# A 1-layer streaming encoder on one core: the MLP's first product as seven block products for pairs of unit blocks and two token thirds, with half weight pieces and a new first strip

## What was changed

The kernel after has the same inputs, outputs and number format. It differs in these parts.

1. **Seven block products.** In groups 1 to 7 the first product is done for pairs of unit blocks, two pairs a group. Channels are halved (blocks 0 to 3, and 4 to 7). For thirds 0 and 1 the product is a 2 x 2 by 2 x 2 block product (two unit blocks, two channel halves, two thirds), done with seven products of blocks in place of eight, of sums of weights and sums of tokens (Winograd's form). Third 2 is done plainly, four half products into two banks. Names in the code: `a`, `b`, `c`, `f` are banks of the seven products, `g` and `h` those of the third 2. A half product is 4 x 3 = 12 multiplications (`half_steps`).
2. **Weight sums.** Weights come as 512 KB loads that hold two unit blocks by one channel half; they are cast and subtracted in half pieces of 512 columns (`half_hi`, `half_lo`, five slots in turn). Four sums of weights per pair are made by VectorE in place in `w_raw` (`weight_sum1` to `weight_sum4`).
3. **Token sums.** Four sums of tokens are needed, each over four blocks: `x_sums` makes three of them per block while group 0's up steps run (six instructions of VectorE for each of four blocks), `x_sums_last` the fourth and the splits during group 0's down steps. They lie in memory of earlier stages, and in third 1 of `xh` and `xl`, which is no longer read by then; the sums kept for later are read by all 14 pairs.
4. **Product sums.** VectorE adds the seven products out of the banks into `product_sum`, `product_sum_more` and `relu`, and squares.
5. **Order of thirds.** The second product takes third 2 first (`LAST_THIRDS`), in groups 1 to 7. Output tiles leave in the order 6, 7, 8, 3, 4, 5, 0, 1, 2 (`Y_ORDER`).
6. **First strip.** SP's loads of rows and weights alternate for four tiles; ScalarE casts units in another order; TensorE turns tile 1 before it starts tile 0 and does 30 extra turns of the identity (`warm`), 10, 6 and 14 of them, into a bank that is not read.

Group 0's first product stays as it was. Loops of ScalarE, VectorE and SP over groups 1 to 6 become written-out code, as TensorE's was.

The diff, cut to the parts spoken of (SP's loads; TensorE's start and its pair; ScalarE's start; VectorE's start, sums, pair and group 0):

```diff
+    def half_unit(n):
+
+        g, x = half_place(n)
+        if x >= 16:
+            return U_MLP + 8 * g + 4 + (x - 16) // 2, x % 2
+        return U_MLP + 8 * g + 2 * (x // 8) + (0, 0, 1, 0, 0, 0, 1, 1)[x % 8], (0, 1, 0, 1, 0, 0, 1, 0)[x % 8]
+
...
@@ -591,16 +716,10 @@
             for j in js:
                 load_unit(sp, strip_unit(s, j), win[:, 2 * j:2 * j + 2, c:c + 512])
 
-        load_xrows(0)
-        strip_units(0, (0,))
-        load_xrows(1)
-        strip_units(0, (1,))
-        for i in range(2, 5):
+        for i in range(4):
             load_xrows(i)
-        strip_units(0, (2,))
-        load_xrows(5)
-        strip_units(0, (3,))
-        for i in range(6, NT):
+            strip_units(0, (i,))
...
+
+        def warm(count):
+
+            for _ in range(count):
+                nc.tensor.transpose(ps[:, 0:P], ident[:], ident[:])
+
+        warm(10)
         turn_rows_pe(pe, 0)
-        pe.wait_ge(g1_rd, 1)
-        for i in range(2):
-            pe.wait_ge(a_lo, 2 * i + 1)
-            strip_step(pe, 0, i, range(0, 4))
-            turn_rows_pe(pe, i + 1)
-        for i in range(2):
-            pe.wait_ge(a_lo, 2 * i + 2)
-            strip_step(pe, 0, i, range(4, KC))
+        warm(6)
+        turn_rows_pe(pe, 1)
+        warm(14)
+        pe.wait_ge(a_lo, 1)
+        strip_step(pe, 0, 0, range(0, 4))
+        turn_rows_pe(pe, 2)
+        pe.wait_ge(a_lo, 3)
+        strip_step(pe, 0, 1, range(0, 4))
+        pe.wait_ge(a_lo, 2)
+        strip_step(pe, 0, 0, range(4, KC))
         turn_rows_pe(pe, 3)
+        pe.wait_ge(a_lo, 4)
+        strip_step(pe, 0, 1, range(4, KC))
...
+        def half_steps(out, n, hi, lo, start, stop):
+
+            a, b = half_cols(wh, n), half_cols(wl, n)
+            for k in range(4):
+                nc.tensor.matmul(out, b[:, k, :], hi(k), start=(start and k == 0), stop=False)
+                nc.tensor.matmul(out, a[:, k, :], lo(k), start=False, stop=False)
+                mm = nc.tensor.matmul(out, a[:, k, :], hi(k), start=False, stop=(stop and k == 3))
+            mm.then_inc(mm_done, 1)
...
+        def pair(g, p):
+
+            bk = PAIR_BANKS[g][p]
+            out = {x: pm[:, bk[x], 0:352] for x in bk}
+            n = half_no(g, 8 * p)
+
+            def bank_wait(i):
+                if p == 0:
+                    pe.wait_ge(bank_free, down_read(g - 1, 18 + i))
+                else:
+                    pe.wait_ge(bank_free, pair_read(g, 0, (1, 0, 6, 7, 2, 8)[i]))
+
+            pe.wait_ge(half_l, n + 1)
+            bank_wait(0)
+            x_steps(out["a"], n, 0, 0)
+            bank_wait(1)
+            x_steps(out["g"], n, 0, 2, stop=False)
+            pe.wait_ge(half_l, n + 2)
+            bank_wait(2)
+            x_steps(out["h"], n + 1, 0, 2, stop=False)
+            pe.wait_ge(half_l, n + 3)
+            x_steps(out["g"], n + 2, 4, 2, start=False)
+            bank_wait(3)
+            x_steps(out["f"], n + 2, 4, 0)
+            pe.wait_ge(half_l, n + 4)
+            if g == 1 and p == 0:
+                pe.wait_ge(t_lo, 16)
+            bank_wait(4)
+            x_steps(out["b"], n + 3, 0, 1)
+            pe.wait_ge(half_l, n + 5)
+            bank_wait(5)
+            half_steps(out["c"], n + 4, t3_hi, t3_lo, True, True)
+            pe.wait_ge(half_l, n + 6)
+            pe.wait_ge(u_relu, 13 + 6 * (g - 1) + 3 * p)
+            half_steps(out["a"], n + 5, t2_hi, t2_lo, True, True)
+            pe.wait_ge(half_l, n + 7)
+            x_steps(out["h"], n + 6, 4, 2, start=False)
+            pe.wait_ge(half_l, n + 8)
+            pe.wait_ge(bank_free, pair_read(g, p, 3))
+            x_steps(out["b"], n + 7, 4, 1)
...
         hi_rows_act(act, 0, 1)
-        split_hi(act, At(1), At(0))
 
         def tile_act(i):
             for g in range(2):
@@ -1212,11 +1444,14 @@
                 hi_rows_act(act, i, g)
 
         tile_act(1)
+        split_hi(act, At(2), At(0))
+        for g in range(2):
+            turn_rows_act(act, 2, g)
+        split_hi(act, At(3), At(0))
+        for g in range(2):
+            hi_rows_act(act, 2, g)
...
@@ -1463,12 +1760,15 @@
         gain_rows_dve(dve, 0, 1)
         split_lo(dve, At(0))
         lo_rows_dve(dve, 0, 0)
+        split_lo(dve, At(1))
         lo_rows_dve(dve, 0, 1)
-        split_lo(dve, At(1))
         tile_dve(1)
         split_lo(dve, At(2))
-        tile_dve(2)
+        for g in range(2):
+            gain_rows_dve(dve, 2, g)
         split_lo(dve, At(3))
+        for g in range(2):
+            lo_rows_dve(dve, 2, g)
         for i in range(3, NQ):
...
+        def x_sums(k):
+
+            one, two = (slice(c, c + w) for c, w in O3[:2])
+            nc.vector.tensor_tensor(tsum[:, k, :], xh[:, k, one], xl[:, k, one], ALU.add)
+            nc.vector.tensor_tensor(tsum[:, 4 + k, :], xh[:, 4 + k, two], xl[:, 4 + k, two], ALU.add)
+            link(dve, nc.vector.tensor_tensor(tsum[:, 8 + k, :], xh[:, k, two], xl[:, k, two], ALU.add), ch)
+            link(dve, nc.vector.tensor_tensor(tsum[:, k, :], tsum[:, 8 + k, :], tsum[:, k, :], ALU.subtract), ch)
+            nc.vector.tensor_tensor(tsum[:, 8 + k, :], tsum[:, 4 + k, :], tsum[:, 8 + k, :], ALU.subtract)
+            nc.vector.tensor_tensor(tsum[:, 4 + k, :], tsum[:, 4 + k, :], tsum[:, k, :], ALU.subtract).then_inc(t_sum, 1)
...
+        def weight_sum3(g, p):
+
+            n = half_no(g, 8 * p)
+            dve.wait_ge(half_l, n + 2)
+            nc.vector.tensor_tensor(half_raw(n), half_raw(n), half_raw(n + 1), ALU.subtract).then_inc(w_sum, 1)
...
+            b = {x: pm[:, bk[x], 0:352] for x in bk}
+            n = half_no(g, 8 * p)
+            f0, f1 = 2 * p, 2 * p + 1
+            relus = 12 + 6 * (g - 1) + 3 * p
+            us = 12 * g + 6 * p
+            if p:
+                half_lo(dve, n + 3)
+            half_lo(dve, n + 4)
+            weight_sum2(g, p)
+            weight_sum4(g, p)
+            half_lo(dve, n + 5)
+            half_lo(dve, n + 6)
+            dve.wait_ge(u_relu, relus + 2)
+            nc.vector.scalar_tensor_tensor(usq[:, 0, :], b["g"], 0.0, relu[:, 0, :], ALU.max, ALU.mult).then_inc(bank_free, 1)
+            u_low(us + 1, f0, 2, 0)
+            dve.wait_ge(mm_done, pair_done(g, p, 4))
+            nc.vector.tensor_tensor(relu[:, 1, :], psum[:], b["f"], ALU.add).then_inc(bank_free, 1)
+            dve.wait_ge(bank_free, pair_read(g, p, 1))
+            square_sum(1)
+            half_lo(dve, n + 7)
+            u_low(us + 2, f0, 0, 1)
+            half_lo(dve, n + 8)
+            half_lo(dve, n + 9)
+            if p == 0:
+                weight_sum3(g, 1)
+            dve.wait_ge(mm_done, pair_done(g, p, 7))
+            nc.vector.tensor_tensor(psum[:], psum[:], b["a"], ALU.add).then_inc(bank_free, 1)
+            dve.wait_ge(bank_free, pair_read(g, p, 2))
+            nc.vector.tensor_tensor(vsum[:], psum[:], b["b"], ALU.add).then_inc(bank_free, 1)
+            dve.wait_ge(bank_free, pair_read(g, p, 3))
+            nc.vector.tensor_tensor(relu[:, 0, :], vsum[:], b["c"], ALU.add).then_inc(bank_free, 1)
+            nc.vector.tensor_tensor(psum[:], psum[:], b["c"], ALU.add).then_inc(bank_free, 1)
+            dve.wait_ge(bank_free, pair_read(g, p, 5))
+            square_sum(0)
+            half_lo(dve, n + 10)
+            dve.wait_ge(u_relu, relus + 3)
+            nc.vector.scalar_tensor_tensor(usq[:, 1, :], b["h"], 0.0, relu[:, 1, :], ALU.max, ALU.mult).then_inc(bank_free, 1)
+            u_low(us + 3, f1, 1, 0)
+            u_low(us + 4, f1, 2, 1)
+            dve.wait_ge(mm_done, pair_done(g, p, 9))
+            nc.vector.tensor_tensor(relu[:, 0, :], vsum[:], b["b"], ALU.add).then_inc(bank_free, 1)
+            dve.wait_ge(bank_free, pair_read(g, p, 7))
+            square_sum(0)
+            if p == 0:
+                weight_sum1(g, 1)
+            dve.wait_ge(mm_done, pair_done(g, p, 10))
+            nc.vector.tensor_tensor(relu[:, 1, :], psum[:], b["c"], ALU.add).then_inc(bank_free, 1)
+            u_low(us + 5, f0, 1, 0)
+            dve.wait_ge(bank_free, pair_read(g, p, 8))
+            square_sum(1)
```

479 lines of the change are left out of this document (358 added, 121 removed).

## The computation

```python
def merge_and_mlp(h, ret_o, fox_o, ga, gb, w_ret_out, w_fox_out, w_o, norm2_g, w_ff1, w_ff2):
    m = jax.nn.sigmoid(ga) * (ret_o @ w_ret_out) + jax.nn.sigmoid(gb) * (fox_o @ w_fox_out)
    h = h + m @ w_o
    u = jax.nn.relu(rmsnorm(h, norm2_g) @ w_ff1)
    return h + (u * u) @ w_ff2
```

## Where the time went without the edit

| | before |
|---|---|
| median of 3 runs | 2152.92 us (2149.41 to 2153.62) |
| the profiled execution | 2148.19 us, span 2146.4 us |
| mean granted clock of TensorE | 0.999 of full speed |
| first strip, 0 to 34 us | TensorE busy 20.02 us |
| 34 to 1396 us (projections, retention, attention, output projection) | TensorE busy 1355.95 us |
| MLP and output, 1396 to 2147 us | TensorE busy 744.57, VectorE 294.06, ScalarE 162.09 us |

### Its profile

The page is one execution under the profiler, slowest core; times in us unless marked ns, Lnnn a source line. Parts: engine busy times, 40 slices in busy tenths (PEclk is TensorE's granted clock), DMA queues, the critical chain, the costliest instruction groups (busy, mean ns, idle before and its releaser), DMA issues.

```text
span 2146.4 us, 31092 instructions
## 1 busy us (share of the span) xinstructions
PE 2120.5 (99%) x12606; PEld 1984.2 (92%) x12606; DVE 1078.0 (50%) x2207; ACT 542.7 (25%) x1103; POOL 57.6 (3%) x102
## 2 busy tenths in 40 slices
PE   7999999999999999999999999999999999999998
PEld 6888888889999899999989999999999999999998
DVE  4564522276665666655665635763333333333343
ACT  4632200022222222231142314331221212122130
POOL 1000000000000000000000000000000000000000
PEclk9999999999999999999999999999999999999999
DMA  5222322334323244336344452111111111111112
GB/s 202 95 81 82 120 92 93 123 117 126 106 88 116 70 126 126 104 104 244 129 137 126 165 181 69 40 30 40 50 50 41 49 50 40 50 49 40 50 40 82
DMA packets 187219, 199.78 MB, mean 93 GB/s; under 512 B 9601, under 2 KB 156745, under 8 KB 187089
## 3 DMA queue, kind: packets, MB, share of 16 engines
q1 hardware_dynamic: 173728, 148.85, 22.6%
q0 software_dynamic: 13360, 49.05, 5.9%
HBM read 144.50 MB, written 53.37 MB: 92 GB/s over the span
## 4 chain that ended last, share of the span: by engine, by line
PE 95%; DVE 3%; ACT 1%; issue 1%; DMA 0%; SPq 0%; ACTq 0%; DVEq 0%
PE ps_mlp L317 38%; PE ps_dense L317 24%; PE ps_mlp L339 18%; PE ps_out L991 4%; PE ps_scores L960 3%; PE ps_turn L944 2%; PE ps_turn L937 1%; PE ps_scores L1036 1%; PE ps_scores L1042 1%; PE ps_scores L1041 1%; DVE w_lo L304 1%; PE ps_turn L942 0%; PE ps_turn L367 0%; PE ps_turn L1073 0%; DVE neg_max L1609 0%
## 5 line engine op out<-in xcount | busy, mean ns | idle before, releaser
L317 PE MATMUL ps_dense<-act_hi,w_lo 128*128 128x352 f32 (+2 forms) x1152 | 384.0, 333 | 0.2 <-DVE act_lo L380 0.2
L317 PE MATMUL ps_dense<-act_hi,w_hi 128*128 128x352 f32 (+2 forms) x1152 | 383.6, 333 | 0.0
L317 PE MATMUL ps_dense<-act_lo,w_hi 128*128 128x352 f32 (+2 forms) x1152 | 383.3, 333 | 0.0
L317 PE MATMUL ps_mlp<-act_hi,w_lo 128*128 128x352 f32 x864 | 280.8, 325 | 0.0
L317 PE MATMUL ps_mlp<-act_lo,w_hi 128*128 128x352 f32 x864 | 279.0, 323 | 0.0
L317 PE MATMUL ps_mlp<-act_hi,w_hi 128*128 128x352 f32 x864 | 278.5, 322 | 0.0
L293 ACT CAST w_hi<-w_raw 128x1024 fp32r<-128x1024 f32 x128 | 133.9, 1047 | 460.3 <-PE ps_mlp L317 283.2
L317 PE MATMUL ps_mlp<-u_hi,w_lo 128*128 128x352 f32 x768 | 248.1, 323 | 0.0
L317 PE MATMUL ps_mlp<-u_lo,w_hi 128*128 128x352 f32 x768 | 246.4, 321 | 0.0
L317 PE MATMUL ps_mlp<-u_hi,w_hi 128*128 128x352 f32 x768 | 246.1, 320 | 0.0
L317 PEld LDWEIGHTS ps_dense<-act_hi,w_hi 128*128 128x128 f32 x1152 | 216.9, 188 | 4.8 <-issue 1.6
(11 more groups left out here) (281 smaller groups left out, 3106.4 us busy)
## 6 DMA issues: line engine op xcount, KB each, us to landing
w_raw<-in_w_in SPq DMA_DIRECT2D x65, 512.0 KB, 4.4
w_raw<-in_w_ff SPq DMA_DIRECT2D x64, 512.0 KB, 4.0
gates<-stage POOLq DMA_DIRECT2D x24, 528.0 KB, 3.5
stage<-gates SPq DMA_DIRECT2D x16, 528.0 KB, 3.6
negc_rows<-neg_cumsum SPq DMA_DIRECT2D x8, 792.0 KB, 7.0
rotated<-stage POOLq DMA_DIRECT2D x8, 536.0 KB, 3.0
fox_out_T<-fox_stage POOLq DMA_DIRECT2D x8, 528.0 KB, 4.7
ret_gate_T<-gates SPq DMA_DIRECT2D x8, 528.0 KB, 4.7
```

The lines of the kernel that those rows point to most:

```text
L317: mm = nc.tensor.matmul(bank(n)[:, 0:w], lhs[:, k, m0:m0 + P], rhs[:, k, c:c + w], start=(x == 0), stop=(x == 3 * kc - 1))
```

## On the chip

The kernel now needs 1.5% less time.

| | before | the change |
|---|---|---|
| median | 2151.80 us (4 runs, 2149.41 to 2153.62) | 2117.32 us (4 runs, 2117.16 to 2120.93) |
| ratio to before | | 0.9845, 95% interval 0.9831 to 0.9860 |
| the profiled execution | 2148.19 us, span 2146.4 | 2117.43 us, span 2115.8 |
| tile 2 of the first strip begins | 33.53 us | 26.01 us |
| from there to the first product with u | 1407.1 us | 1409.8 us |

The four stretches in the lower half are differences of starts of TensorE's rows; their changes, -7.5, +2.7, -25.0 and -0.8, make up the 30.6 us between the two spans. TensorE's count of matrix instructions fell by 138: 168 multiplications fewer and the 30 turns.

What follows compares the result with a forecast made beforehand. TensorE, busy 99% of the span, was taken as the bound. Multiplications -26.9, group 0 +3.5, clock +1.7 and first strip -8.0 give -29.7 us: 2148.2 profiled becomes 2118.5, plus 4.7 to the median, 2123; range 2112 to 2135.

Steps and rivals of the forecast that it cites:

- Multiplications: In the 14 pairs of groups 1 to 7, 168 fewer multiplications of 0.160 us each save 26.9 us.
- Pairs at zero: In groups 1 to 7 VectorE's added work fits beside TensorE: zero cost, upper end 7 us.
- 0.55 us of slack: At the second product's start, u parts for the middle third are ready 0.55 us early, with the last third first.
- The rule on VectorE's pipe: If each VectorE instruction waited for an emptied pipe, a pair takes 18.2 us and the sum is 1 to 2 longer.
- Group 0: Token sums put VectorE behind: a 2.8 us TensorE wait, 3.5 us lost in all, plus 1.7 (or zero) of clock.
- The third piece: In group 0, the last u parts come about 0.7 us late once more.
- The first strip: Earlier weight casts bring TensorE to tile 2 at 25.2 us, not 33.5; 8.0 us taken as saved.
- I keep that distance: Last step: the profiled execution lies 4.7 us below the runs' median, so 2118.5 becomes 2123 us.
- the rivals: First strip gains nothing: 2131, chance 0.10; VectorE bounds the pairs: slower, 0.04; late weights in the groups: 2153, 0.02.
- One sign of being wrong: In the first strip, a wait for weights at 20 to 30 us would show the prediction wrong.

Runs made afterwards that it cites:

- e4: The change with the fourth set of group 0's token sums moved behind output block 2 of its second product; 2113.61 us, ratio 0.9827.
- e6: The change with three more linked VectorE sums in each pair, between the readings of banks a and b; 2133.92 us, ratio 0.9919.
- e7: The change with three more VectorE sums in each pair, ahead of the square of third 2; 2117.33 us, ratio 0.9848.
- e13: The change with one more VectorE sum in each pair, between the readings of banks a and b; 2118.40 us, ratio 0.9852.
- e8: The change with the second product of groups 1 to 6 in the order of thirds 0, 1, 2; 2143.75 us, ratio 0.9963.
- e5: The change with 18 turns of the identity put into TensorE's wait in group 0; 2117.00 us, ratio 0.9844.
- e3: The change without the 30 extra turns of the identity; 2117.35 us, ratio 0.9843.
- e1: The change with the first strip as before (loads, casts, turns; no extra turns); 2126.58 us, ratio 0.9883.
- e2: The kernel before with the new first strip alone, MLP as before; 2142.12 us, ratio 0.9957.

## Looking back

### Why the prediction held, and where it was off

- **Multiplications.** 26.9 us was forecast. From the first product with u to the last multiplication the profile has 25.0 less; the clock's 1.7 in the same stretch belongs to it, which makes 26.7. e4, which loses no clock there, has 26.3 less (668.1 for the 694.4 of before, 1440.6 to 2135.0). Right.
- **Pairs at zero.** No wait of TensorE in 14 pairs. The tightest place was named, with 0.4 us of slack. In the second pair of a group in the trace of the change VectorE ends the reading of bank b at 1697.85, and TensorE wants the bank at 1698.50:

```profile
1696.78 0.52 DVE L2315 TENSOR_TENSOR product_sum<-product_sum,ps_mlp 128x352 f32<-128x352 f32 x1 [0.52 <-PE ps_mlp L1281]
1697.33 0.52 DVE L2317 TENSOR_TENSOR product_sum_more<-product_sum,ps_mlp 128x352 f32<-128x352 f32 x1
1697.89 0.52 DVE L2319 TENSOR_TENSOR relu<-product_sum_more,ps_mlp 128x352 f32<-128x352 f32 x1
1698.32 0.51 DVE L2320 TENSOR_TENSOR product_sum<-product_sum,ps_mlp 128x352 f32<-128x352 f32 x1
```

  That is 0.65, or 0.5 without the 0.15 that the release takes; in the first pair, where VectorE comes to bank a from a weight sum and not from a wait, it is 0.40, the forecast figure. e6, e7 and e13 show that this place and not the sum of work decides. That the last third's place at the front makes the second product fit was argued from 0.55 us of slack; e8 shows what the other order costs.
- **The rule on VectorE's pipe.** The Trainium skill (VectorE: DVE Perf Modes, section The DRAIN you can't avoid) would have each of the six token sums start when the one ahead is done. They start 0.43, 0.44, 0.55, 0.56 and 0.44 us apart with 0.52 each: the independent ones overlap, the linked ones don't, as read in the earlier trace rows. So the trace differs from the rule as the prediction used it. The section itself has an exception that the prediction left out, that a next instruction which is not held starts earlier, and the rows agree with that.
- **Group 0.** 2.8 us of wait was forecast, 2.69 came; 1.7 of clock, 1.7 came. The third piece, 0.7 us for the last u parts, did not show in the change: at the lower clock TensorE asked for them later, so that the one loss covered the other; e5, at full clock, has that wait, 0.20 us. So the 5.2 us forecast for group 0 were 4.0, the 2.7 and 1.3 of e4, which also shows that one set of sums made both losses. The 1.7 was no certain cost: the prediction gave zero as the other end, and e13 came out there. The Trainium skill's warning of gaps (TensorE: Matmul & The Clock Gate, section Why this matters for your kernels) agrees with this place, 1.7 us lost behind 2.69. In the change and its variants the clock also fell behind waits of 2.07 to 2.69 us, shorter than the gaps that it warns of; there the measurement decides.
- **The first strip.** Tile 2 at 25.2 was forecast, 26.0 came, because the last unit was there 0.8 us later than forecast (18.49 for 17.7): it was requested 0.7 sooner and took 6.8 us in place of the median of 5.3. That TensorE would find the unit in time was wrong: with the turns the first half of tile 0 took 2.9 us (10.45 to 13.31) and not 4.3, TensorE came to the unit about 1.5 us before the forecast 20.1, and waited 2.08. Since the unit set the end in any case, this hardly showed in the time. The turns were costed at nothing for the right reason: what they win goes into the wait for that unit (e3).
- **The step that failed** is the last one, "I keep that distance" of 4.7 us between the profiled execution and the median. The sum against the profile was -29.7, and the profiles differ by 30.8 (2148.19 to 2117.43). The medians differ by 34.5. The profiled execution of before was faster than every timed run of it; the change's is at its median. The distance had two sources. The 2152.9 was the median of three runs, and all 39 runs of before on record have 2150.8, 2.1 lower. And the profiled execution kept more of its clock than most: it has a mean granted clock of 0.999, and of the 35 runs of before beside the experiments the 14 with 0.999 have a median of 2149.9 us, the 14 with 0.998 one of 2151.2, the 7 with 0.997 one of 2152.8. Three of the change's four runs have 0.999, as its profile. e1's profile shows where before can lose more: the clock fell behind both waits of the old strip, and the slow start was longer, 2.3 us that the profile of before does not have. So the strip that the change removes costs more in many runs than in the one that was profiled; e1 and e2 put it at 9.2 in medians. How often its clock falls twice is not shown, since the timed runs have no trace of their strip.

None of the rivals came: the strip gained, no pair waits, and the weights were cast in time (TensorE waited for none of them from group 1 on). One sign of being wrong did come, at the edge of its window: a wait for weights, the 2.08 us that end at 20.85.

### What to carry to other kernels

A product taken off a busy TensorE is worth its full time only if the added work on the other engine fits place by place. Follow the engine from bank to bank and compare each reading with the moment at which TensorE wants the bank back: 1.6 us in one place cost 16.6 us over 14 pairs, and the same work elsewhere nothing. When a sum is made against one profiled execution, ask which waits in it could go the other way in another run before its distance to the median is carried over.

### What was not expected of the hardware

- A wait of TensorE costs about 0.24 us more than the idle time in its row: 14 waits of 13.3 us made 16.6. A row lasts 0.32 us where starts are 0.16 apart, which hides 0.16, and the second start behind the wait comes 0.08 late. A start held for 0.04 us in e13 shows no idle time at all, only a row of 0.40 in place of 0.32.
- Whether the clock falls to the lower level behind a wait of 2 to 2.8 us differs from execution to execution. It fell behind 2.07 (e6), 2.19 (e8), 2.34 (e1) and 2.36 us (e4) in the strip, in six of seven profiles in group 0 and behind four waits of 2.7 out of six in e8. It stayed behind 2.08 (the change), 2.34 (e2) and 2.35 us (before) in the strip and behind 2.57 in group 0 (e13). The same old strip kept it behind 2.35 us in one profile and lost it behind 2.34 in another. Each fall cost about 1.7 us.
